# An encoder layer on eight cores: mixer A's keys and queries produced with channels on partitions, x in channel slices, and all of mixer A's row maxima under the value products

## The chip, the cores and the metric

The kernel runs on all 8 cores of one Trainium2 chip. The metric is the device time in microseconds of the slowest core. Each core holds a quarter of one of two sequences: it computes keys and values for all 1024 tokens of its sequence and queries, attention and the feed-forward part for 256 own tokens and one neighbour on each side (NQ = 258). There is no communication between cores.

## The reference, cut to what matters

```
hn = rmsnorm(x, g_attn);  proj = hn @ w_in          # 1024 -> 3*512 + 256 + 128 + 32
qa, ka, va, c_q, c_kv, k_rope = split(proj)
qa, ka = rope(qa), rope(ka)                         # 8 heads x 64
o_a = dilated_attention(qa, ka, va)                 # windows (128,1) (512,4) (2048,16), merged
qb  = rmsnorm(c_q, g_q_lora) @ w_uq;  kv = rmsnorm(c_kv, g_kv_lora) @ w_ukv
o_b = dense_attention(...)                          # 8 heads, 64 + 32 rotary, values 64
x   = x + concat(rmsnorm(o_a), rmsnorm(o_b)) @ w_o
u   = depthwise_conv(rmsnorm(x, g_ffn) @ w_up);  x = x + (silu(gate) * val) @ w_down
y   = rmsnorm(x, g_final)
```

Sequence 1024, width 1024, hidden width 2816, all in float32. The change touches the first half: from x to mixer A's queries, keys and values and to the low-rank query and key of mixer B.

## The kernel before, in words

**Precision.** Every product is made of three passes. Each operand is split into a high part (a cast to fp32r) and a low part (the difference), and TensorE adds hi x hi, lo x hi and hi x lo (`passes3`, L337). ScalarE makes the high parts, VectorE or GpSimd the low parts.

**The projection of x** is a list of jobs (`JOBS`, L64). A unit is a group of columns of `w_in`: `kc` (keys of heads 0 to 3 and the low-rank key with its rotary part, 416 columns), `k` (heads 4 to 7, 256), `cq` (low-rank query, 256), two `q`, two `v`. A job is a unit by a tile of 128 tokens: 8 tiles for keys and values, 3 for queries, 41 jobs in all. x stands as weights (channels by tokens), `w_in` streams, so a product has tokens on partitions; 24 matmuls of 416 or 256 columns each (L713). Jobs use four banks in turn. x comes transposed by token tiles of 512 KB (`load_x`); each is multiplied with the gain on GpSimd (L518), cast on ScalarE (L1006) and split on VectorE (L1302). w parts are split at L1000, L1297, L525. The factor 1/rms of a token is found from x's rows (`row_squares` on ScalarE, `rows_rrms` on VectorE) and is multiplied into the rotary tables and into the values when they leave PSUM.

**Rotation.** A key or query job (22 of the 41) is rotated on VectorE (`rotate`, L1327 to L1333), cast and copied on ScalarE (L1082, L1084), its low part made on GpSimd (L535), and the pair high and low of four heads is transposed on TensorE (`transpose_heads`, L673: four 128x128 transposes a job) and copied by ScalarE into `khl` (keys, high on 64 partitions and low on the other 64) or `qhh` (queries, high twice), L1025 and L1023. The queries' low part stays with tokens on partitions (`qlo_a`).

**Mixer A's maxima.** The softmax of a query needs its row maximum first (`max_scores`, L683: 128 queries against 1024 keys, two matmuls of 512 columns into one PSUM pair; `row_max`, L1363, adds the log of how many patterns reach the key and takes the maximum in one pass). There are 24 (8 heads x 3 query tiles). One follows each of the last 13 jobs (`EARLY_A`), eleven stand inside the attention (`STEP_A`: three in heads 1, 2 and 4, one in heads 3 and 5). The negated maximum enters the scores as one more row: `query_lo` (L697) transposes a head's low part with its maximum column, ScalarE copies it to `qlo` (L1029), and a row of -1 in `k2` subtracts it.

**What sets the order.** Everything is written out by hand: each engine has one program in fixed order, and semaphores with constant counts tie them. An instruction that waits holds up all behind it on its engine. SyncE issues all DMAs in one queue, and waits there too.

**After mixer A** the low-rank query, the low-rank key and the shared rotary key are transposed on TensorE (L811, L816, L820), split, and multiplied with the up-projections (`PREP`); then come mixer B's attention, the output projection and the feed-forward part.

Of the kernel before, what the change touches and what calls it, by code (L numbers as in the profile page):

```python
# [60 lines left out]
UNITS = (("kc", 0, COL + KVC, NT), ("k", 4, COL, NT), ("cq", 0, RQ, NQT), ("q", 0, COL, NQT), ("q", 4, COL, NQT),  # L61
         ("v", 0, COL, NT), ("v", 4, COL, NT))
W_BUF = (0, 1, 2, 3, 1, 2, 3)
JOBS = [(u, t) for u, unit in enumerate(UNITS) for t in range(unit[3])]  # L64
KIND = [UNITS[u][0] for u, t in JOBS]
LAST_JOB = [max(i for i, (u, t) in enumerate(JOBS) if u == v) for v in range(len(UNITS))]
U_OFF = [sum(UNITS[v][2] for v in range(u)) * NK for u in range(len(UNITS))]
ROTARY, LOW_RANK = ("kc", "k", "q"), ("kc", "cq")


def count_before(i, *kinds):
    return sum(k in kinds for k in KIND[:i])
# [14 lines left out]
FIRST_MAX = 28  # L87
N_EARLY_A = len(JOBS) - FIRST_MAX
EARLY_A = {FIRST_MAX + i: MAXIMA[i] for i in range(N_EARLY_A)}

N_STEP_A = (0, 3, 3, 1, 3, 1)
STEP_A = {h: MAXIMA[N_EARLY_A + sum(N_STEP_A[:h]):][:n] for h, n in enumerate(N_STEP_A)}
N_EARLY_B = 2 * NQT + 1
N_STEP_B = (2, 3, 3, 3, 3, 3)
STEP_B = {h: MAXIMA[N_EARLY_B + sum(N_STEP_B[:h]):][:n] for h, n in enumerate(N_STEP_B)}

# [23 lines left out]
def encoder_kernel(nc: bass.Bass, xt, xr, xres, w_in, w_uq, w_uk, w_uv, w_o, w_up, w_down, small, g_lora, g_final,  # L120
                   conv_wb, ident, sel, cos_a, sin_a, cos_b, sin_b, logc_t, logc_q, out):
    with ExitStack() as ctx:
# [9 lines left out]
        R_K, R_P, R_W, R_C, R_QA = 5, 69, 138.5, 178.5625, 191.75  # L132
# [10 lines left out]
        g_ffn, flags = smallt[:, 16:24], smallt[:, 24:26]  # L143
# [1510 lines left out]
```

## Time and profile before

| | us |
|---|---|
| three runs | 571.64, 570.34, 586.84; median 571.64 |
| the profiled execution, its own time | 570.54 |
| its span on the slowest core (core 3) | 568.8 |
| spans of the eight cores | 565.2 to 568.8 |
| TensorE matmul busy | 526.8 (93%) |
| VectorE, ScalarE, GpSimd busy | 366.0, 288.7, 246.8 |
| chain that ended last | TensorE 83%, VectorE 8% |

The span runs from the first to the last instruction; the execution's own time is 1.7 us more. Matmuls overlap their neighbours, so TensorE's price is the distance from one start to the next. "Idle before" is how long an engine stood in front of an instruction, and the name behind the arrow is who released it. Times of rows are microseconds from the span's start, means are ns.

### The profile page before, as it was taken

The numbers are of one execution on the slowest core, as the hardware profiler recorded it, in microseconds if no ns is written. First come the engines' busy times: TensorE is split into PE (matmuls) and PEld (weight loads), VectorE is DVE, ScalarE is ACT, GpSimd is POOL, SyncE is SP. The second block draws the span as 40 slices with busy tenths as digits, with TensorE's granted clock in tenths as the row PEclk, the third lists the DMA queues.
The fourth block names the chain that finished last, engine by engine and source line by source line (L and its number), as shares of the span: only waits on it lengthen the run. The fifth ranks groups of instructions, "written<-read, shape, count | busy, mean of one in ns | idle before, by whom it ended". The sixth has DMA issues, their size and how long they took to land.

```text
span 568.8 us, 8858 instructions; the slowest of 8 cores (565.2 to 568.8 us)
## 1 busy us (share of the span) xinstructions
PE 526.8 (93%) x3506; PEld 490.6 (86%) x3506; DVE 366.0 (64%) x505; ACT 288.7 (51%) x519; POOL 246.8 (43%) x166
## 2 busy tenths in 40 slices
PE   2899999999989999869999995979999999999993
PEld 2899999999978888657899995979999999999992
DVE  3564652553447865937355369996877787787774
ACT  4687443461124555627445563475465455456454
POOL 2663442341021513400003237457766766766752
PEclk9899999999998999969999997999999999999998
DMA  8980504221120000700300286034355355355411
GB/s 231 339 264 30 149 7 143 77 86 31 47 83 13 1 1 0 134 18 28 122 0 1 75 255 226 2 111 164 137 218 197 148 211 201 144 213 203 164 41 74
DMA packets 14992, 65.26 MB, mean 115 GB/s; under 512 B 1757, under 2 KB 2525, under 8 KB 11239
## 3 DMA queue, kind: packets, MB, share of 16 engines
q1 hardware_dynamic: 14951, 64.69, 33.9%
q8 instruction: 28, 0.46, 0.3%
q14 instruction: 13, 0.11, 0.0%
HBM read 61.51 MB, written 1.05 MB: 110 GB/s over the span
## 4 chain that ended last, share of the span: by engine, by line
PE 83%; DVE 8%; issue 4%; DMA 2%; ACT 2%; SPq 1%; ACTq 0%; DVEq 0%
PE pair L713 23%; PE pair L914 20%; PE pair L662 12%; PE pair L975 10%; PE pair L759 10%; PE pair L683 4%; DMA xtok<-in_xr 2%; PE pair L673 2%; DVE xg_lo L1502 1%; DVE on L1519 1%; DVE qf L1452 1%; PE pair L697 1%; DVE scaled L1467 1%; PE pair L736 1%; DVE at_lo L1302 0%
## 5 line engine op out<-in xcount | busy, mean ns | idle before, releaser
L713 PE MATMUL pair<-w_hi,at_hi 128*128 128x256 f32 (+1 forms) x328 | 101.2, 308 | 13.2 <-DVE w_lo L1297 11.2
L713 PE MATMUL pair<-w_hi,at_lo 128*128 128x256 f32 (+1 forms) x328 | 98.8, 301 | 0.0
L713 PE MATMUL pair<-w_lo,at_hi 128*128 128x256 f32 (+1 forms) x328 | 98.7, 301 | 0.0
L914 PE MATMUL pair<-xn_hi,wu_hi 128*128 128x258 f32 x336 | 95.4, 284 | 3.3 <-POOL xn_lo L639 1.8
L914 PE MATMUL pair<-xn_hi,wu_lo 128*128 128x258 f32 x336 | 95.3, 284 | 0.0
L914 PE MATMUL pair<-xn_lo,wu_hi 128*128 128x258 f32 x336 | 94.8, 282 | 0.0
L617 POOL TENSOR_TENSOR wu_lo<-wu_st,wu_hi 128x1024 fp32r<-128x1024 f32 x22 | 73.8, 3355 | 39.0 <-ACT wu_hi L1218 39.0
L713 PEld LDWEIGHTS pair<-w_hi,at_hi 128*128 128x128 f32 x328 | 63.9, 195 | 14.2 <-issue 11.2
L1482 DVE TENSOR_TENSOR wd_lo<-wd_st,wd_hi 128x1024 fp32r<-128x1024 f32 x22 | 68.4, 3111 | 2.2 <-ACT wd_hi L1222 1.7
L914 PEld LDWEIGHTS pair<-xn_hi,wu_hi 128*128 128x128 f32 x336 | 63.5, 189 | 5.0 <-issue 2.0
L713 PEld LDWEIGHTS pair<-w_lo,at_hi 128*128 128x128 f32 x328 | 63.9, 195 | 0.8
L914 PEld LDWEIGHTS pair<-xn_lo,wu_hi 128*128 128x128 f32 x336 | 63.6, 189 | 0.7
L713 PEld LDWEIGHTS pair<-w_hi,at_lo 128*128 128x128 f32 x328 | 63.7, 194 | 0.2
L914 PEld LDWEIGHTS pair<-xn_hi,wu_lo 128*128 128x128 f32 x336 | 63.4, 189 | 0.0
L1116 ACT ACTIVATE prob<-pair 128x516 f32<-128x516 f32 x64 | 37.5, 599 | 40.0 <-DVE pair L1393 22.4
L1276 ACT CAST hh<-hf 128x256 fp32r<-128x256 f32 x22 | 8.9, 406 | 79.6 <-POOL hf L648 79.6
L1365 DVE TENSOR_REDUCE qlo_b<-pair 128x1 f32<-128x1024 f32 (+1 forms) x24 | 29.2, 1219 | 29.8 <-PE pair L683 29.8
L573 POOL TENSOR_TENSOR o_t<-oh,rden 128x258 f32<-128x258 f32 x8 | 7.8, 980 | 89.8 <-DVE rden L1403 89.6
L1363 DVE CUSTOM_DVE_ANT_0 pair<-pair,log_q 128x1024 f32<-128x1024 f32 (+1 forms) x24 | 29.4, 1227 | 26.2 <-PE pair L683 26.2
L1218 ACT CAST wu_hi<-wu_st 128x2048 fp32r<-128x2048 f32 x22 | 41.8, 1901 | 0.0
L1530 DVE SCALAR_TENSOR_TENSOR conv<-pair,convt,conv 128x256 f32<-128x256 f32 x44 | 21.1, 480 | 31.4 <-ACT conv L1264 31.4
L648 POOL TENSOR_TENSOR hf<-conv,conv 128x256 f32<-128x256 f32 x22 | 35.8, 1628 | 3.5 <-ACT conv L1269 3.5
(220 smaller groups left out, 1306.3 us busy)
## 6 DMA issues: line engine op xcount, KB each, us to landing
wu_st<-in_w_up SPq DMA_DIRECT2D x22, 1024.0 KB, 6.7
wd_st<-in_w_down SPq DMA_DIRECT2D x22, 512.0 KB, 4.5
w_st<-in_w_in SPq DMA_DIRECT2D x12, 512.0 KB, 6.5
xst<-in_xt SPq DMA_DIRECT2D x8, 512.0 KB, 10.2
xtok<-in_xr SPq DMA_DIRECT2D x8, 512.0 KB, 6.8
wo_st<-in_w_o SPq DMA_DIRECT2D x4, 1024.0 KB, 7.8
w_st<-in_w_in SPq DMA_DIRECT2D x4, 416.0 KB, 7.9
kb_hi<-krt_hi SPq DMA_DIRECT2D x1, 1056.0 KB
```

The lines of the kernel that those rows point to most:

```text
L617: pool.tensor_tensor(wu_lo[j % 3][:, 1], wu_st[j % 3][:, 1], wu_hi[j % 3][:, 1].bitcast(F32), ALU.subtract).then_inc(s_ulv, 1)
L648: pool.tensor_tensor(hf[e][:], conv[e][0][:], conv[e][1][:], ALU.mult).then_inc(s_h, 1)
L662: mm = pe.matmul(dst, lhs, rhs, start=(m == 0), stop=(m == n - 1))
L713: mm = pe.matmul(dst, lhs, rhs, start=(k == 0 and m == 0), stop=(k == NK - 1 and m == 2))
L759: mm = pe.matmul(o_bank[:, 0:NQ], mx.values(h, c), prob[h % 2][:, c], start=(c == 0), stop=(c == NT - 1))
L914: mm = pe.matmul(dst, lhs, rhs, start=(k == 0 and m == 0), stop=(k == NK - 1 and m == 2))
L975: mm = pe.matmul(pair[3 - tt][:, c], lhs, rhs, start=(j == 0 and m == 0), stop=(j == NF - 1 and m == 2))
L1116: act.activation(prob[h % 2][:, c], st_pair(i), ACT.Exp).then_inc(s_p, 1)
L1218: act.copy(wu_hi[j % 3][:], wu_st[j % 3][:]).then_inc(s_uh, 1)
L1363: dve.tensor_tensor_reduce(sc, sc, log_q2[:] if t == NQT - 1 else log_q[:, t], 1.0, -3e38, ALU.add, ALU.max, to).then_inc(s_mx, 1)
L1365: dve.tensor_reduce(to, sc, AXX, ALU.max).then_inc(s_mx, 1)
L1482: dve.tensor_tensor(wd_lo[j % 3][:], wd_st[j % 3][:], wd_hi[j % 3][:].bitcast(F32), ALU.subtract).then_inc(s_dl, 1)
```

## The change

The projection is turned round for keys, queries and the low-rank query: `w_in` stands as weights (channels by 128 output channels), x streams, and the product has channels on partitions and tokens along the row.

- **Units** are now `k` (512 columns, 8 parts), `q` (512, 4 parts), `cq` (256), `x` (low-rank key, shared rotary key and head pair 0's values: 288 columns) and `y` (the other values: 384). Jobs: the keys of tokens 0 to 511, four blocks of 128 channels done together slice by slice as x and w land; four query blocks (258 tokens); four key blocks of tokens 512 to 1023; two low-rank query blocks; then `x` and `y` with tokens on partitions as before, 8 tiles each. 30 jobs of 24 matmuls.
- **x** is loaded in slices of 128 channels by 512 tokens (256 KB) into the place of its low part. ScalarE multiplies with the gain and casts in one pass (`x_hi`, L1097); the low part is one VectorE operation (`x_lo`, L1432), or, for five of the eight slices of the second half, two on GpSimd (L523, L525).
- **1/rms** must now lie along the row: VectorE writes it on diagonals (`diag`, in the place of `kl[1]`), TensorE spreads them with a matrix of ones (`spread_rrms`, L731, after the second query block and after the seventh key block), VectorE multiplies the tables (`scale_tables`). x's rows are squared later than before.
- **Rotation** exchanges channels, which are partitions now: one product of 128 partitions, four of 32 and a sum (L1467, L1470, L1482), 512 or 258 columns long. ScalarE then writes the high parts into `khl` (`keys_hi`, L1110, L1111), GpSimd makes the low part (`keys_lo`, L538), ScalarE puts it on the other 64 partitions (`keys_lo_stacked`, L1119); queries take four copies a pair (`queries_hi`, L1128). The 88 head transposes and six of the low-rank query are gone.
- **The low-rank query** is normalised with channels on partitions: squares on ScalarE, a sum over partitions on TensorE (L693, two fp32 matmuls after job x2), root, reciprocal and products; it is split before the attention.
- **Maxima.** All 24 stand in the projection, two in each job from the end of x3 to the middle of y7, against the values. The column of maxima is a tile of its own, `m_a`; `query_lo` transposes only that, and the queries' low part is made on GpSimd per head (`query_rows_lo`, L572). Odd heads use all 128 rows of `k2` and `qlo`, with zeros in the unused half.
- `v_a` and `v_b` have 3 column groups instead of 4 (one shared block of ones). Tiles are placed anew.

The core of the diff:

```diff
+UNITS = (("k", WA, 8), ("q", WA, 4), ("cq", RQ, 2), ("x", KVC + P, 2), ("y", WA - P, 2))
...
+JOBS = [("k", b, 0) for b in range(PAIRS)] + [("q", b, 0) for b in range(PAIRS)] + [("k", b, 1) for b in range(PAIRS)]
+JOBS += [("cq", b, 0) for b in range(2)] + [("x", t, 0) for t in range(NT)] + [("y", t, 0) for t in range(NT)]
...
+SLICES_DVE, SLICES_POOL = (0, 2, 4), (1, 3, 5, 6, 7)
...
-EARLY_A = {FIRST_MAX + i: MAXIMA[i] for i in range(N_EARLY_A)}
...
+FIRST_MAX = FIRST["x"] + 3
...
+            def spread_rrms(half):
+
+                pe.wait_ge(s_diag, 4 * half + 4)
+                if half:
+                    pe.wait_ge(s_rot, PAIRS + 1)
+                to = bank(7 if half == 0 else 4)
+                for t in range(4):
+                    mm = pe.matmul(to[:, t * P:(t + 1) * P], ones, diag[:, t], start=True, stop=True)
+                mm.then_inc(s_rr, 1)
...
+            for k in range(NK):
+                pe.wait_ge(s_xlo, k + 1)
+                w_ready(U_K, k)
+                for b in range(PAIRS):
+                    mm = add_slice(bank(b), k, channel_passes(U_K, k, b, halves[0]))
...
+                    if n == 0:
+
+                        pe.wait_ge(s_khl, 2 * PAIRS)
...
+                        if a == 0:
+                            on_pool = k in SLICES_POOL
+                            pe.wait_ge(s_xlo_p if on_pool else s_xlo, SLICES_POOL.index(k) + 1 if on_pool else NK + SLICES_DVE.index(k) + 1)
...
+            def keys_hi(n):
+
+                b, c = n % PAIRS, halves[n // PAIRS]
+                act.wait_ge(s_kr, n + 1 if n < PAIRS else n + PAIRS + 1)
+                act.copy(khl[:, 2 * b + 1, c], kf[n % 2][:])
+                act.copy(khl[0:HA, 2 * b, c], kf[n % 2][0:HA]).then_inc(s_khi, 1)
+
+            def keys_lo_stacked(n):
...
+                act.wait_ge(s_kl, n + 1)
...
+            act.wait_ge(s_rr, 1)
+            act.copy(r_row[:], bank(7)[:, 0:NQ]).then_inc(s_rrow, 1)
+            for k in range(4):
+                x_hi(1, k)
+            keys_hi(0)
+            for k in range(4, NK):
+                x_hi(1, k)
+            row_squares(4)
+            keys_hi(1)
+            row_squares(5)
+            keys_lo_stacked(0)
+            row_squares(6)
+            keys_hi(2)
+            row_squares(7)
+            keys_lo_stacked(1)
+            for part in range(2):
+                w_hi_split(U_CQ, part)
+            keys_hi(3)
+            keys_lo_stacked(2)
+            queries_hi(0)
+            for part in range(2):
+                w_hi_split(U_X, part)
+            queries_hi(1)
+            keys_lo_stacked(3)
+            queries_hi(2)
+            queries_hi(3)
+            keys_hi(4)
+            values_out(FIRST["x"])
+            keys_hi(5)
+            keys_lo_stacked(4)
+            values_out(FIRST["x"] + 1)
+            act.wait_ge(s_c1, 2)
+            act.activation(cq_sq[:], cq[:], ACT.Square).then_inc(s_css, 1)
+            keys_hi(6)
+            keys_lo_stacked(5)
+            w_hi_split(U_Y, 0)
+            values_out(FIRST["x"] + 2)
+            keys_hi(7)
+            keys_lo_stacked(6)
+            w_hi_split(U_Y, 1)
+            act.wait_ge(s_cs, 1)
+            act.activation(cq_sd[:], bank(4)[:, 0:NQ], ACT.Sqrt, bias=eps[:, 0:1], scale=1.0 / RQ).then_inc(s_csd, 1)
+            keys_lo_stacked(7)
...
+                if t == 4:
+                    dve.wait_ge(s_rr, 1)
+                    dve.wait_ge(s_khl, PAIRS)
                 dve.reciprocal(rs[:, t:t + 1], sd[:, t:t + 1]).then_inc(s_rs, 1)
+                dve.wait_ge(s_rs, t + 1)
+                dve.tensor_scalar(diag[:, t % 4], idn[:], rs[:, t:t + 1], None, ALU.mult).then_inc(s_diag, 1)
...
+                dve.scalar_tensor_tensor(ra[:, 0:n], src, scale, cos, ALU.mult, ALU.mult)
+                for to, take in ((0, 1), (1, 0), (2, 3), (3, 2)):
+                    to, take = slice(to * ROT, (to + 1) * ROT), slice(take * ROT, (take + 1) * ROT)
+                    op = dve.scalar_tensor_tensor(rb[to, 0:n], src[take], scale, sin[to], ALU.mult, ALU.mult)
+                op.then_inc(s_rot, 1)
...
+            for n, (h, t) in enumerate(MAXIMA_A):
+                if n == 0:
+                    dve.wait_ge(s_mq, 16)
...
+                if n == 2:
+                    dve.wait_ge(s_pads, 5)
+                    query_rank_lo()
+                if n == 2 * (FIRST["y"] + 2 - FIRST_MAX):
+                    key_rank_norm()
+                row_max(MixerA, h, t)
```

On VectorE, at the first key jobs of the second half; `pair` is a PSUM pair of banks, `kr` and `kf` the rotated keys. Before, between two splits:

```order
L1327 TENSOR_TENSOR ra<-pair,cosa 128x256
L1328 TENSOR_TENSOR rb<-pair,sina 128x4x32
L1329 TENSOR_TENSOR rb<-pair,sina 128x4x32
L1333 TENSOR_TENSOR kr_78<-ra,rb 128x256
L1327 TENSOR_TENSOR ra<-pair,cosa 128x256
L1328 TENSOR_TENSOR rb<-pair,sina 128x4x32
L1329 TENSOR_TENSOR rb<-pair,sina 128x4x32
L1333 TENSOR_TENSOR kr_79<-ra,rb 128x256
```

and now, from the tables' scaling:

```order
L1454 TENSOR_TENSOR cosa<-pair,cosa 128x512
L1455 TENSOR_TENSOR sina<-pair,sina 128x512
L1467 SCALAR_TENSOR_TENSOR ra<-pair,cosa 128x512
L1470 SCALAR_TENSOR_TENSOR rb<-pair,sina 32x512 x4
L1482 TENSOR_TENSOR kf_84<-ra,rb 128x512
L1432 SCALAR_TENSOR_TENSOR at_lo<-at_st,smallt,at_hi 128x512 x2
L1467 SCALAR_TENSOR_TENSOR ra<-pair,cosa 128x512
L1470 SCALAR_TENSOR_TENSOR rb<-pair,sina 32x512 x4
L1482 TENSOR_TENSOR kf_85<-ra,rb 128x512
L1432 SCALAR_TENSOR_TENSOR at_lo<-at_st,smallt,at_hi 128x512
```

A rotation had four operations of 128 or 256 columns, it has six of 512; the x splits of slices 0, 2 and 4 stand between rotations 0, 1 and 2.

On ScalarE, from the spread factor (`r_row`) to the fourth row block's squares; `kf` is the rotated key, `khl` the stacked one:

```order
L1176 COPY r_row<-pair 128x258
L1097 ACTIVATE at_hi<-at_st,smallt 128x512 x4
L1110 CAST khl<-kf_84 128x512
L1111 CAST khl<-kf_84 64x512
L1097 ACTIVATE at_hi<-at_st,smallt 128x512 x4
L1102 ACTIVATE xtok_78,ss<-xtok_78 128x1024
L1104 ACTIVATE sd<-ss,eps 128x1
```

Before, while x came in, one token tile's work on ScalarE read:

```order
L1056 ACTIVATE cosa<-cosa,rs 128x64
L1057 ACTIVATE sina<-sina,rs 128x64
L1063 ACTIVATE crkv<-pair,rs 128x160
L1025 CAST khl<-pair 128x4x128
L1006 CAST at_hi<-xst_73 128x8x128
L1084 CAST ktok_82<-kr_78 128x4x64
L1011 ACTIVATE xtok_76,ss<-xtok_76 128x1024
L1013 ACTIVATE sd<-ss,eps 128x1
```

What moved: the copy of the spread factor stands ahead of x's second half, and its slices 4 to 7 stand behind the casts of rotation 0; before, a tile of x (`at_hi`) stood between the copies of one job and the cast of the next.

On TensorE, at the end of the projection; `m_a` holds the maxima. Before:

```order
L713 MATMUL pair<-w_lo_66,at_hi 128x256
L713 MATMUL pair<-w_hi_70,at_lo 128x256
L683 MATMUL pair<-khl,qhh 128x512 x2
L662 MATMUL pair<-qhh,khl 128x258
L662 MATMUL pair<-qlo_first,k_108 128x258
L662 MATMUL pair<-qhh,khl 128x258
```

and now:

```order
L752 MATMUL pair<-w_lo_76,at_hi 128x384
L752 MATMUL pair<-w_hi_64,at_lo 128x384
L721 MATMUL pair<-idn,m_a 65x128 x3
L693 MATMUL pair<-qhh,khl 128x258
L693 MATMUL pair<-qlo_first,k_113 128x258
L693 MATMUL pair<-qhh,khl 128x258
```

The transposes of head 0's maxima stand between the last value job and the first scores; before, a maximum stood there.

## Rows read from the trace of the kernel before

**Rows 1.** Busy us by stretch: PE, PEld, DVE, ACT, POOL, then clock, DMA.

```profile
11.25:165.10 153.85, 151.92 (x1101) 148.89 (x1101) 75.31 (x153) 72.74 (x159) 55.56 (x42) 0.99 0.36 114
165.10:225.40 60.30, 57.93 (x328) 50.79 (x327) 43.28 (x67) 31.45 (x61) 19.70 (x16) 0.97 0.07 23
```

**Rows 2.** What TensorE waited for: us in total, times, longest.

```profile
PE pair L713 <- DVE w_lo L1297: 11.2, 1, 11.2
...
PE pair L713 <- DVE at_lo L1302: 1.9, 1, 1.9
```

**Rows 3.** TensorE timeline: start, duration, line, operation, count, idle before.

```profile
16.59 0.55 PE L713 MATMUL pair<-w_hi,at_hi 128*128 128x416 f32 x1
16.93 0.55 PE L713 MATMUL pair<-w_lo,at_hi 128*128 128x416 f32 x1
...
20.74 0.69 PE L713 MATMUL pair<-w_hi,at_hi 128*128 128x416 f32 x1 [1.93 <-DVE at_lo L1302]
...
41.26 0.35 PE L713 MATMUL pair<-w_hi,at_lo 128*128 128x416 f32 x1
41.45 0.60 PE L673 MATMUL pair<-idn,ktok 128*128 128x128 f32 x4
...
42.07 0.35 PE L713 MATMUL pair<-w_lo,at_hi 128*128 128x416 f32 x1
```

**Rows 4.** TensorE timeline: 256 columns, and a maximum between two jobs.

```profile
62.74 0.28 PE L713 MATMUL pair<-w_lo,at_hi 128*128 128x256 f32 x1
62.86 0.28 PE L713 MATMUL pair<-w_hi,at_lo 128*128 128x256 f32 x1
...
138.01 0.63 PE L683 MATMUL pair<-khl,qhh 128*128 128x512 f32 x2
138.47 0.28 PE L713 MATMUL pair<-w_hi,at_hi 128*128 128x256 f32 x1
```

**Rows 5.** VectorE and ScalarE timelines at the start: what the DMA released.

```profile
6.24 0.69 DVE L1370 TENSOR_TENSOR xst<-xst,smallt 128x512 f32<-128x512 f32 x1 [6.24 <-DMA xst<-in_xt]
...
12.67 0.89 ACT L1000 CAST w_hi<-w_st 128x832 fp32r<-128x832 f32 x1 [0.69 <-DMA w_st<-in_w_in]
```

**Rows 6.** ScalarE timeline: squares of a row block, and casts.

```profile
31.02 1.05 ACT L1011 ACTIVATE xtok<-xtok 128x1024 f32<-128x1024 f32 x1
...
32.40 0.34 ACT L1056 ACTIVATE cosa<-cosa,rs 128x64 f32<-128x64 f32 x1
...
112.98 0.62 ACT L1082 CAST ktok<-kr 128x512 fp32r<-128x512 f32 x1 [0.29 <-DVE kr L1333]
113.51 1.04 ACT L1000 CAST w_hi<-w_st 128x1024 fp32r<-128x1024 f32 x1
```

**Rows 7.** VectorE: a group (busy us, mean ns), and two stretches of its timeline.

```profile
L1532 DVE SCALAR_TENSOR_TENSOR conv<-pair,convt,conv 128x256 f32<-128x256 f32 x44 | 21.3, 484 | 1.6
...
121.94 2.19 DVE L1344 SCALAR_TENSOR_TENSOR crkv<-crkv,rs,glora 128x128 f32<-128x128 f32 x8
...
239.19 2.60 DVE L1439 TENSOR_TENSOR kb_lo<-pair,kb_hi 64x512 fp32r<-64x512 f32 x4
```

**Rows 8.** GpSimd groups: busy us, mean ns.

```profile
L578 POOL TENSOR_TENSOR uv_lo<-uv_st,uv_hi 128x512 fp32r<-128x512 f32 x1 | 1.3, 1274 | 0.0
...
L539 POOL TENSOR_SCALAR cosq<-cosa 128x192 f32<-128x192 f32 x1 | 0.7, 690 | 0.0
```

**Rows 9.** TensorE and VectorE timelines: the last early maximum.

```profile
164.63 0.62 PE L683 MATMUL pair<-khl,qhh 128*128 128x512 f32 x2
...
165.29 1.23 DVE L1363 CUSTOM_DVE_ANT_0 pair<-pair,log_q 128x1024 f32<-128x1024 f32 x1 [2.05 <-PE pair L683]
```

**Rows 10.** TensorE timeline: transposes of the low-rank query.

```profile
218.91 0.82 PE L811 MATMUL pair<-idn,crq 128*128 128x128 f32 x6
```

**Rows 11.** GpSimd and VectorE timelines: a split beside a rotation.

```profile
102.67 2.49 POOL L525 TENSOR_TENSOR w_lo<-w_st,w_hi 128x1024 fp32r<-128x1024 f32 x1 [1.15 <-ACT w_hi L1000]
...
103.67 1.78 DVE L1333 TENSOR_TENSOR kr<-ra,rb 128x256 f32<-128x256 f32 x1
```

More of the change, by code:

```diff
@@ new lines, in _ @@
+            sp.dma_start(selt[:], sel).then_inc(s_const, 16)
+            for t in range(3):
+                load_rows(t)
+            load_tables(0)
+            load_rows(3)
+            for k in range(NK):
+                load_x(1, k)
+            for t in range(4, NT):
+                load_rows(t)
+            load_tables(1)
+            sp.dma_start(convt[:], conv_wb).then_inc(s_const, 16)
+            sp.wait_ge(s_prod, 2 * PAIRS)
+            for u in (U_CQ, U_X):
+                for part in range(UNITS[u][2]):
+                    load_w(u, part)
@@ new lines, in _ @@
+            sp.wait_ge(s_prod, FIRST["x"])
+            for part in range(UNITS[U_Y][2]):
+                load_w(U_Y, part)
+            sp.wait_ge(s_kr, N_ROPE)
+            sp.dma_start(log_q[:], logc_q[:, 0:NQT - 1]).then_inc(s_mq, 16)
+            sp.wait_ge(s_khl, 2 * PAIRS)
+            for table, values in ((cosb, cos_b), (sinb, sin_b)):
+                sp.dma_start(table[:], values).then_inc(s_tabl[1], 16)
+            sp.wait_ge(s_prod, FIRST["y"])
+            sp.dma_start(log_q2[:], logc_q[0:Q_TILES[2][1], NQT - 1]).then_inc(s_mq, 16)
@@ new lines, in _ @@
+            for k in SLICES_POOL:
+                x_lo(k)
+            keys_lo(0)
+            pool.wait_ge(s_rr, 1)
+            keys_lo(1)
+            keys_lo(2)
+            for part in range(2):
+                w_lo_split(U_CQ, part)
+            keys_lo(3)
+            for part in range(2):
+                w_lo_split(U_X, part)
+            for n in range(PAIRS, 2 * PAIRS):
+                keys_lo(n)
+            for part in range(2):
+                w_lo_split(U_Y, part)
+            pool.wait_ge(s_prod, FIRST["x"])
@@ new lines, in w_k, with channel_passes, add_slice @@
+            def w_k(tiles, u, k):
+                size = tiles[u][0].shape[1]
+                return tiles[u][k // size][:, k % size]
+            def channel_passes(u, k, b, c):
+                ch = slice(b * P, (b + 1) * P)
+                return passes3(w_hi[u][:, k, ch], w_k(w_lo, u, k)[:, ch], at_hi[:, k, c], at_lo[:, k, c])
+            def add_slice(dst, k, passes):
+                for m, (lhs, rhs) in enumerate(passes):
+                    mm = pe.matmul(dst, lhs, rhs, start=(k == 0 and m == 0), stop=(k == NK - 1 and m == 2))
+                return mm
@@ new lines, in _ @@
+            act.wait_ge(s_small, 16)
+            for k in range(NK):
+                x_hi(0, k)
+                w_hi_split(U_K, k)
+            for part in range(UNITS[U_Q][2]):
+                w_hi_split(U_Q, part)
+            for t in range(4):
+                row_squares(t)
+            act.wait_ge(s_rr, 1)
[5 more added lines that the diff above has]
+                x_hi(1, k)
```

850 lines of the change are left out of this document (435 added, 415 removed).

## The prediction

> **What bounds the kernel now.** I read the stages first (busy time by stretch), then TensorE's waits, then its timeline, then the helpers' timelines. The projection of x ends at 165.1, and between 11.25 and 165.1 TensorE is busy for 151.9 of 153.9 us; in mixer A's attention for 57.9 of 60.3 [rows 1]. It waits long only for its first operands, 11.2 us, and once 1.9 us for an x tile [rows 2]. So TensorE's own stream sets the end, and its price is read from the distance of starts, not from the busy times, which overlap: 0.19 us for a matmul of 416 columns, and four transposes with their gaps cost 42.07 - 41.45 - 0.19 = 0.43 us [rows 3]; 0.12 us for 256 columns, 0.46 us for a pair of 512, so 0.23 each [rows 4]. 288 and 384 columns lie on the line between: 0.133 and 0.175. The 416-column matmul takes 0.34 us in the first 6 us of work [rows 3], where TensorE runs at 1.2 GHz after standing idle, not at 2.4.
>
> The sum checks: 8 jobs x 24 x 0.19 = 36.5; 33 jobs x 24 x 0.12 = 95.0; 22 groups of transposes x 0.43 = 9.5; 13 maxima x 0.46 = 6.0; together 147.0. The wait of 1.9 and 26 matmuls at the low clock (17 from 11.25 on, 9 from 20.74 on, x 0.16 = 4.1) bring 153.0 of the window's 153.9.
>
> **TensorE's stream after the change.** Keys: 8 jobs x 24 x 0.23 = 44.2. Queries and low-rank query: 6 x 24 x 0.12 = 17.3. The x jobs (288 columns): 25.5, the y jobs (384): 33.6. Total 120.6 for 131.5, a gain of 10.9. The 22 groups of transposes go: 9.5. New are two spreads of the RMS factors (four fp32 matmuls of 128 columns each, which run in two passes; I take 1.0 a spread, between one group of transposes, 0.43, and four matmuls of 512, 0.92, with the waits of a turn) and the low-rank square sum, 0.9. The 11 maxima that leave the attention cost 11 x 0.46 = 5.1 here and give 5.1 back there: nothing, as both stages are TensorE's.
>
> **The start.** Before, TensorE needs a whole x tile, scaled, split, and a weight part of 416 KB. The tile's 512 KB are seen at 6.24, and 4 x 416 KB more at 12.67: 0.26 MB per us [rows 5]. Now the first slice is 256 KB of x (half a tile, so about 1 us sooner, 5.3) and 256 KB of w (6.2), then a cast on ScalarE (0.62, [rows 6]) and a difference on VectorE (0.7, [rows 7]). TensorE starts at about 7.7 for 11.25; 7.0 and 9.5 are the bounds. Each later slice lands 1.6 to 2.0 us after the last one, against 12 x 0.23 = 2.8 us of matmuls: the wait of 1.9 goes. Fourteen matmuls at the low clock cost 14 x 0.2 = 2.8 for 4.1.
>
> Without any wait the stage would end at 7.7 + 120.6 + 2.0 + 0.9 + 24 x 0.46 + 2.8 = 145.0, which is 20.1 sooner.
>
> **What is late next.** The helpers now stand in chains between TensorE's jobs. Prices: ScalarE 0.53 from one 512-column cast to the next, 0.95 to 1.0 for 1024, 1.38 for one row block of squares with its root (31.02 to 32.40) [rows 6]. With a per-partition factor I add 0.08 (0.61). VectorE: a three-operand operation of 256 columns takes 0.48, eight of 128 columns 2.19, so 1.04 ns per column and a start every 0.67 us at 512; a 64x512 difference starts every 0.64 [rows 7]. One rotation of 512 columns is 5 such (I take it that 32 partitions cost what 128 do, as the length of the row sets the time), a turn of 0.13, and the sum: 4.2 us; of 258 columns 2.6. GpSimd: 1.27 for a 512-column difference; 0.69 for a scaling of 192 columns [rows 8], so between 0.75 and 1.7 at 512; I take 1.2, near the difference, hence 2.5 per x slice.
>
> (a) Key job 8, the first of the second half. Keys' first half ends at 32.7, two query jobs 38.5, first spread 39.5. VectorE scales the tables until 41.4 and ends rotation 0 at 45.6. ScalarE copies the factor row (40.0), scales x slices 0 to 3 (42.5), and then stands in front of keys_hi(0) until 45.6; slices 5, 6 and 7 come at 48.0 to 49.3, and GpSimd ends them at 48.0 + 3 x 2.5 = 55.5. TensorE was ready at 45.2 and is done with job 8 at 56.2 for 50.8: 5.4 us.
>
> (b) The second spread. It needs the roots of rows 4 to 7, whose diagonals lie in kl[1], so VectorE waits for keys_lo_stacked(3). ScalarE's queue from 49.3: squares 50.7; keys_hi(1) 52.2; squares 53.6; keys_lo(0), which GpSimd can do only after slice 7 (56.8), 57.9; squares 59.3; keys_hi(2) 60.4; squares 61.8; stacked(1) 62.8; two weight parts 64.8; keys_hi(3) 65.8; stacked(2) 66.9; queries 68.2; two parts 70.4; queries 71.7; stacked(3) 72.8. The diagonals follow at 74.7. TensorE has done jobs 9 and 10 at 56.2 + 11.1 + 2.0 (clock) = 69.3: it waits 5.4.
>
> (c) The first maximum needs all keys. From the last low-rank query job VectorE owes three rotations (0.5 + 12.6), ScalarE then a keys_hi, a stack, a weight part of 1536 columns, a root and the last stack: 18.2 us. TensorE has x0 to x3 and the square sum, 13.7: a wait of 4.5.
>
> (d) The first maxima stand behind the low-rank query's norm and its low part on VectorE: 1.0 + 1.6. The keys' rank norm (eight operations of [rows 7], about 3.7 in all) lies between maxima 13 and 14. TensorE may issue a maximum only 1.9 to 2.0 us after the one before (164.63 to 165.29 + 1.23, [rows 9]), its turn is 2.1 in x jobs and 2.6 in y jobs, so the rest is hidden and this one costs 1.9.
>
> Each of the first three waits drops the clock. Before, a wait of 1.9 us cost nine slow matmuls, 1.4 us; I take 2.0 each, 6.0 in all. Waits and clock: 5.4 + 5.4 + 4.5 + 2.6 + 1.9 + 6.0 = 25.8.
>
> **Beyond the stage.** Before, the first scores follow the last maximum at once, as head 0's query part was made early; now transposes and a copy stand before them: +0.9. The six low-rank transposes (0.8) and a gap behind them go from the end of mixer A [rows 10]: -0.9. The wait for the shared keys' DMA after it and all later stages keep their instructions.
>
> **Sum.** -20.1 + 25.8 - 5.1 + 0.9 - 0.9 = +0.6. On the profiled execution's 570.5 (span 568.8 and 1.7 around it) this is 571.1; the median of the runs lies 1.1 above that execution, which is within what runs differ by, so I forecast 571. The unknown ends: GpSimd's slice 1.9 to 3.6 us moves (a) by -2 to +5; the lock below moves (b) and (c) by 0 to +6; the clock 1.4 to 2.8 a wait, -2 to +3; the start -0.7 to +1.8.
>
> **A rule against the change.** GpSimd's difference at 102.67 lasts 2.49 us, and VectorE's sum of 256 columns at 103.67, which takes 0.42 alone, lasts until 105.45, just past GpSimd's end; the rotation's products, read from PSUM, never stretch [rows 11]. So the sums and x splits of the new chain can lose up to GpSimd's rest. The Trainium skill, "SBUF — State Buffer", section "SBUF: two separate sides", says that the port pair which the two share is locked for a whole instruction and the loser fully blocks, also where a VectorE operation has two SBUF inputs. By that rule, the trace agrees.
>
> **The rivals.** Helpers keep up (0.30). For it: ScalarE is busy for 72.7 and VectorE for 75.3 of 153.9 us before [rows 1]. Against: what counts here are chains, not shares. All waits gone: 571.1 - 25.8 = 545; half: 558. It counts as faster once more than 11.4 of the 25.8 is gone.
> The lock and GpSimd decide (0.20), slower. At 3.6 us a slice, slice 7 is done at 48.0 + 10.8 = 58.8 (+3.3); each of two rotations ahead of (b) and three ahead of (c) loses up to 1.3 behind a 512-column difference (+6.5), and one clock drop more (+2): 583. It decides from some 2.9 us a slice together with 1 us lost at each sum; below that it stays within 2%.
> The maxima are not hidden (0.05 of the middle case): if their turn is 2.4 and not 2.0, the nine under x jobs add 3 us: 574.
>
> **Chances.** Within 2% (about what a measurement of this kernel can tell from no change) 0.50, faster 0.30, slower 0.20. The likeliest case alone spans 563 to 580; with the neighbours the range is 552 to 583.
>
> **What would show it.** First matmul at 7 to 9.5 us; waits of TensorE for GpSimd's at_lo (3 to 9 us), for the diagonals on VectorE (3 to 8), for the keys' casts ahead of the first maximum (3 to 7); last job's end near 171; attention of mixer A about 4 us shorter. No such waits, and an end near 145 to 155, would prove me wrong on the fast side; an end past 180 on the slow side.

## The result: 2.0% slower, 582 us where 571 was forecast

The changed kernel takes 582.8 us in the profiled execution (span 581.0) and 582.2 in another; the kernel before takes 570.5 (span 568.8). Executions in which some cores show a lower granted clock are left out of the comparisons, but for a few that the ratios of two later versions take in, whose spans are therefore read on the other cores too. The ratio is 1.020 (1.017 to 1.023). The forecast of 571 us, within 2%, was wrong: the sum gave +0.6 us and 12.2 came. The time lies just under the 583 of the slower rival, at the end of the range.

TensorE by stretch in the changed kernel, on its slowest core (columns as in [rows 1]: the stretch and its length, busy time of TensorE, its weight loads, VectorE, ScalarE, GpSimd, then the granted clock and the DMA). The stretches are the first half of the keys; up to TensorE's arrival at the second spread; up to the first maximum; up to the end of the last job; attention of mixer A to its last denominator:

```profile
7.96:32.72 24.76, 24.76 (x97) 20.19 (x97) 14.97 (x20) 14.49 (x21) 0.00 (x0) 1.00 0.99 289
32.72:71.75 39.03, 33.09 (x177) 27.52 (x175) 28.71 (x46) 26.93 (x50) 23.12 (x15) 0.91 0.72 204
71.75:114.13 42.38, 28.95 (x180) 27.10 (x181) 29.01 (x51) 23.88 (x47) 14.94 (x9) 0.87 0.19 62
114.13:180.70 66.57, 62.18 (x338) 58.76 (x339) 39.14 (x65) 12.76 (x42) 9.65 (x11) 0.93 0.07 22
182.05:238.44 56.39, 53.86 (x300) 47.20 (x300) 27.61 (x42) 30.80 (x59) 21.09 (x23) 0.94 0.08 25
```

Where [rows 1] had 151.9 busy of 153.9 us, TensorE now stands idle for 5.9 us in the second stretch and 13.4 in the third, and no helper is busy for more than 74% of either. The waits, beside those of [rows 2]:

```profile
PE pair L731 <- DVE kl L1444: 8.8, 2, 8.0
PE pair L752 <- DVE w_lo L1427: 8.0, 1, 8.0
...
PE pair L706 <- ACT khl L1119: 5.4, 1, 5.4
PE pair L752 <- DVE at_lo L1432: 4.4, 2, 3.3
PE pair L706 <- DVE m_a L1537: 4.4, 3, 1.6
...
PE pair L752 <- POOL at_lo L525: 0.7, 1, 0.7
```

L731 is a spread (kl holds the diagonals), L752 a product, L706 a maximum. The waits of a letter, (a) to (e), are those of the prediction: (a) key job 8, (b) the second spread, (c) the first maximum, (d) the two maxima behind it, (e) the keys' norm. The same waits in TensorE's timeline (start, duration, operation, idle time before it):

```profile
7.96 0.77 PE L752 MATMUL pair<-at_hi,w_hi 128*128 128x512 f32 x1 [7.96 <-DVE w_lo L1427]
...
32.72 0.28 PE L752 MATMUL pair<-at_hi,w_hi 128*128 128x258 f32 x1
...
39.44 1.13 PE L731 MATMUL pair<-kl,selt 128*128 128x128 f32 x8 [0.81 <-DVE kl L1444]
...
47.50 0.47 PE L752 MATMUL pair<-at_hi,w_hi 128*128 128x512 f32 x1 [1.13 <-DVE at_lo L1432]
...
54.04 0.50 PE L752 MATMUL pair<-at_hi,w_hi 128*128 128x512 f32 x1 [3.28 <-DVE at_lo L1432]
...
58.09 0.80 PE L752 MATMUL pair<-at_hi,w_hi 128*128 128x512 f32 x1 [0.72 <-POOL at_lo L525]
...
79.74 2.08 PE L731 MATMUL pair<-kl,selt 128*128 128x128 f32 x8 [7.99 <-DVE kl L1444]
...
114.13 1.22 PE L706 MATMUL pair<-khl,qhh 128*128 128x512 f32 x2 [5.44 <-ACT khl L1119]
...
119.86 1.22 PE L706 MATMUL pair<-khl,qhh 128*128 128x512 f32 x2 [1.63 <-DVE m_a L1537]
```

The first matmul starts at 7.96 and the first half of the keys ends at 32.72, where 7.7 and 32.7 were forecast. All that is lost comes behind that. The largest wait, (b), ended when ScalarE had stacked the fourth key block and VectorE had then written the diagonals:

```profile
75.61 1.25 ACT L1119 CAST khl<-kl 64x512 fp32r<-64x512 f32 x2
```
```profile
76.99 0.16 DVE L1442 RECIPROCAL rs<-sd 128x1 f32<-128x1 f32 x1 [3.62 <-ACT khl L1119]
77.19 1.32 DVE L1444 TENSOR_SCALAR kl<-idn,rs 128x128 f32<-128x128 f32 x1
```

The first scores start at 182.05 (165.35 before, so 16.7 later), attention to its last denominator takes 56.39 (60.09 before, 3.7 shorter), the rest 0.8 less: the span is 12.2 longer.

### The profile page after: what moved, and what is told of

It is laid out like the page before. It is cut to its first block, busy times and chain, and to the rows that moved or that the text cites. A ratio compares the mean times of both kernels' runs of the same rounds, so it can differ in the third digit from the quotient of the medians.

```text
span 581.0 us, 8132 instructions; the slowest of 8 cores (576.4 to 581.0 us)
## 1 busy us (share of the span) xinstructions
PE 517.8 (89%) x3168; PEld 470.7 (81%) x3168; DVE 384.8 (66%) x506; ACT 293.7 (51%) x518; POOL 241.0 (41%) x163
## 4 chain that ended last, share of the span: by engine, by line
PE 67%; DVE 12%; ACT 8%; DMA 5%; issue 5%; POOL 2%; SPq 1%; ACTq 0%; DVEq 0%; POOLq 0%
PE pair L1006 20%; PE pair L693 12%; PE pair L1067 10%; PE pair L850 10%; PE pair L752 9%; PE pair L706 4%; DMA xtok<-in_xr 2%; DMA at_st<-in_xt 2%; ACT w_hi L1091 1%; DVE rb L1470 1%; ACT khl L1119 1%; DVE xg_lo L1693 1%; DMA w_st<-in_w_in 1%; DVE on L1710 1%; DVE qf L1643 1%
## 5 line engine op out<-in xcount | busy, mean ns | idle before, releaser
L648 POOL TENSOR_TENSOR wu_lo<-wu_st,wu_hi 128x1024 fp32r<-128x1024 f32 x22 | 73.8, 3353 | 39.1 <-ACT wu_hi L1349 39.1
L1249 ACT ACTIVATE prob<-pair 128x516 f32<-128x516 f32 x64 | 37.5, 600 | 36.6 <-DVE pair L1586 19.1
L752 PE MATMUL pair<-at_hi,w_hi 128*128 128x512 f32 (+1 forms) x112 | 42.4, 379 | 13.1 <-DVE w_lo L1427 8.0
L752 PE MATMUL pair<-w_hi,at_hi 128*128 128x288 f32 (+1 forms) x128 | 41.7, 326 | 0.0
L752 PE MATMUL pair<-at_lo,w_hi 128*128 128x512 f32 (+1 forms) x112 | 41.6, 372 | 0.0
L752 PE MATMUL pair<-w_lo,at_hi 128*128 128x288 f32 (+1 forms) x128 | 41.5, 324 | 0.0
L752 PE MATMUL pair<-at_hi,w_lo 128*128 128x512 f32 (+1 forms) x112 | 41.4, 369 | 0.0
L752 PE MATMUL pair<-w_hi,at_lo 128*128 128x288 f32 (+1 forms) x128 | 41.3, 323 | 0.0
L752 PEld LDWEIGHTS pair<-at_hi,w_hi 128*128 128x128 f32 x112 | 23.1, 206 | 17.8 <-issue 9.2
```

What stands on the lines that cost most here:

```text
L648: pool.tensor_tensor(wu_lo[j % 3][:, 1], wu_st[j % 3][:, 1], wu_hi[j % 3][:, 1].bitcast(F32), ALU.subtract).then_inc(s_ulv, 1)
L752: mm = pe.matmul(dst, lhs, rhs, start=(k == 0 and m == 0), stop=(k == NK - 1 and m == 2))
L1249: act.activation(prob[h % 2][:, c], st_pair(i), ACT.Exp).then_inc(s_p, 1)
```

## The experiments

Two theories stood against each other. A: TensorE's waits are the loss, each with the low clock behind it, and they add. B: a helper's chain is the bound, above all VectorE's twelve rotations, and a wait that is removed comes back at the next one. All times are set against the changed kernel's 582 us and its ratio of 1.020 to the kernel before.

**The second spread.** The diagonals of rows 4 to 7 lay in a key buffer and so waited for the fourth stacked key block.

```diff
+        diag2 = place("diag2", [P, 4, P], F32, 199.5)
...
-                    dve.wait_ge(s_rr, 1)
-                    dve.wait_ge(s_khl, PAIRS)
+                    dve.wait_ge(s_prod, 2 * PAIRS)
...
             rotate(3)
+            for t in range(4, NT):
+                rows_rrms(t)
             rotate(4)
             rotate(5)
-            for t in range(4, NT):
-                rows_rrms(t)
```

> The diagonals of rows 4 to 7 get a space of their own and are made before the query rotations instead of behind the fourth stacked key block, so the second spread should be ready near 67 us and TensorE should not wait for it (it waited 8.0 us at 71.7). Theory A, the waits add: TensorE gets the wait back with its clock drop, 8.0 + 2.1 + 1.0, so about 571.7 us. Theory B, VectorE's chain of rotations is the bound and a wait that is removed moves on to the first maximum: the chain itself gains the 3.6 us in which VectorE stood idle at 73.4 and about 3 us behind it, the first maximum comes at 107 to 108 instead of 114.1 with a wait of 5 or more ahead of it, so about 576 us. Rival: VectorE simply stalls elsewhere and nothing is gained, 583.

Measured: 571.6 to 573.3 us, ratio 1.004 (1.002 to 1.006), where theory A had named 571.7. The spread started at 71.94 with no wait, the first maximum at 104.32 instead of 114.13, the first scores at 172.19 instead of 182.05. The wait in front of the first maximum did not take over what was removed:

```profile
PE pair L707 <- ACT khl L1120: 6.3, 1, 6.3
PE pair L753 <- DVE at_lo L1433: 4.4, 2, 3.3
PE pair L707 <- DVE m_a L1537: 4.4, 3, 1.6
```

Its chain starts at the low-rank query's jobs, whose products VectorE scales before it rotates key block 9, and that came forward with TensorE. It is 6.3 for 5.4 because VectorE, busy with key block 8 until 84.9, got to the scaling 0.8 us behind the start of x0 (84.12), where in the changed kernel it had stood waiting. So the edit, a space of their own for the diagonals and with it an earlier place in VectorE's queue, took back 10 us: the wait of 8.0, a spread at the low clock (1.7 for 0.9 us), and slow matmuls behind it.

**Key job 8.** Five x slices to VectorE, three to GpSimd, and ScalarE casts all eight ahead of the first keys.

```diff
-SLICES_DVE, SLICES_POOL = (0, 2, 4), (1, 3, 5, 6, 7)
+SLICES_DVE, SLICES_POOL = (1, 2, 4, 5, 7), (0, 3, 6)
...
+            x_hi(1, 0)
+            x_hi(1, 1)
             act.wait_ge(s_rr, 1)
             act.copy(r_row[:], bank(7)[:, 0:NQ]).then_inc(s_rrow, 1)
-            for k in range(4):
+            for k in range(2, NK):
                 x_hi(1, k)
             keys_hi(0)
-            for k in range(4, NK):
-                x_hi(1, k)
...
```

> The second half of x is split five slices on VectorE and three on GpSimd (0, 3, 6) and ScalarE casts all eight before it turns to the first keys, so key job 8 should lose most of its 5.1 us of waits and 3.1 us of slow clock. Theory A (the waits add): TensorE is 7 us ahead from then on, 575.5 us. Theory B (VectorE's chain is the bound): the second spread comes when VectorE and ScalarE let it, TensorE waits for it 7 us longer than the 8.0 it did, and the whole stays at 581 to 584 us.

Measured: 580.6 us (one execution). Job 8's waits were down to 2.1 us, and the wait at the second spread had grown:

```profile
PE pair L731 <- DVE kl L1444: 13.6, 2, 10.8
...
PE pair L706 <- ACT khl L1119: 5.4, 1, 5.4
PE pair L752 <- DVE rb L1470: 2.1, 2, 2.0
```

The spread came at 79.28 (79.74). The first spread came 1.4 us later here, so the distance between the two is the better measure: 38.4 us for 40.3, and over the eight cores 37.5 to 39.1 for 40.2 to 40.3. Of the 5.1 us of waits at job 8 some 2 got through, the rest was spent in front of the spread. So theory B holds for most of it: what job 8 gives back is mostly lost again as long as (b) stands behind it. Both edits together:

> The early diagonals and the five x slices on VectorE together, run again on another day of the chip. If the gain at key job 8 was lost in the slices' run only because the spread stood behind the fourth stacked key block, it now gets through: 572.9 less 5 to 7, so 566 to 568 us. If VectorE's chain is the bound, the wait at the first maximum grows by what is gained and the time stays at 571 to 573.

Measured: 571.4 to 573.7 us in four executions, and 579.9 in the profiled one, which the ratio takes in: 1.007 (1.002 to 1.013), no better than the diagonals alone. On core 3, whose span was 568.7, TensorE stood 2.5 us for a bank at 53.18, behind VectorE's rotation of key block 1; it started the second spread at 66.49, and then stood 3.25 us in front of the first low-rank query job, which waits for the scaled tables, behind VectorE's query rotations. With (b) gone, VectorE's queue is next.

**What made the second spread late.** Three candidates: VectorE's rotations, GpSimd's slices, the order of the queues. First shorter rotations, which leave out the exchange of the two rotary halves:

```diff
-    for to, take in ((0, 1), (1, 0), (2, 3), (3, 2)):
-        op = dve.scalar_tensor_tensor(rb[to, 0:n], src[take], scale, sin[to], ALU.mult, ALU.mult)
-    op.then_inc(s_rot, 1)
+    dve.scalar_tensor_tensor(rb[:, 0:n], src, scale, sin, ALU.mult, ALU.mult).then_inc(s_rot, 1)
```

> Leaves out the exchange of the two rotary halves: the sine product is one operation over 128 rows instead of four over 32, everything else as it was. VectorE loses 2.1 us in each key rotation and 1.3 in each query rotation, 22 us in all. Theory B (VectorE's chain sets the waits): the wait of 8.0 at the second spread and that of 5.4 at the first maximum shrink to under 2 each with their clock drops, about 565 us. Theory A' (ScalarE's queue and GpSimd's slices set them): the spread still waits for the fourth stacked key block, which ScalarE reaches at 73 or later, and the gain is 5 us or less, 578 us or more.

Measured: 579.8 and 579.9 us, ratio 1.017 (1.013 to 1.021). VectorE was busy for 361.1 us instead of 384.8, and the spread started at 79.98, 40.2 us behind the first: VectorE stood from 66.5 to 77.42 waiting for the stacked block. The wait in front of the first maximum fell only from 5.4 to 4.1.

```profile
76.04 1.25 ACT L1119 CAST khl<-kl 64x512 fp32r<-64x512 f32 x2
```
```profile
77.42 0.16 DVE L1442 RECIPROCAL rs<-sd 128x1 f32<-128x1 f32 x1 [10.89 <-ACT khl L1119]
```

Then shorter slices on GpSimd, which leaves out their scaling:

> The changed kernel, whose GpSimd leaves out the scaling of its five x slices (the low parts are then x less the rounded scaled x), so a slice costs it 1.3 us instead of 2.9. Theory: GpSimd's five slices hold up the stacking of key block 0, and with it ScalarE's whole queue up to the fourth stacked block that the second spread waits for; slices end near 50 instead of 58, the stacking starts 5 us or more sooner, the spread comes near 75 instead of 79.7 and the whole takes 576 to 578 us. Rival: ScalarE's own work and VectorE's rotations lead to the fourth stacked block just as late; key job 8 waits 3 us less but the spread stays within 1 us of 79.7, and the whole at 581 to 583.

Measured: 580.0 and 581.3 us, ratio 1.016 (1.013 to 1.019). On core 7 GpSimd was done with the slices at 55.1 and the spread came at 79.08, 38.0 us behind the first spread instead of 40.3; over the eight cores it was 36.5 to 38.8 us. So the slices hold 1.5 to 3.8 us of the 8, between theory and rival. Last the order alone:

```diff
-            for part in range(2):
-                w_hi_split(U_CQ, part)
+            w_hi_split(U_CQ, 0)
             keys_hi(3)
             keys_lo_stacked(2)
+            w_hi_split(U_CQ, 1)
+            keys_lo_stacked(3)
             queries_hi(0)
             for part in range(2):
                 w_hi_split(U_X, part)
             queries_hi(1)
-            keys_lo_stacked(3)
...
-            for part in range(2):
-                w_lo_split(U_CQ, part)
+            w_lo_split(U_CQ, 0)
             keys_lo(3)
+            w_lo_split(U_CQ, 1)
```

> The changed kernel with the fourth stacked key block earlier: on ScalarE it stands behind the first part of the low-rank query's weights instead of behind both parts, two query blocks and the x weights, and GpSimd makes its low part between the two weight parts. Neither VectorE's rotations nor GpSimd's slices are touched, and the diagonals keep their place. If the order of the two queues is what made the second spread late, ScalarE ends the block at 72 instead of 76.9, VectorE goes on to the diagonals when its second query rotation ends at 73.4, the spread comes 3.5 to 4.5 us sooner against the first spread (40.3 us after it in the changed kernel) and the whole takes 578 to 579 us. If something else holds it up, the distance stays above 39 us and the time at 581 to 583.

Measured: 577.2 to 578.3 us, ratio 1.012 (1.010 to 1.014). The spread came 35.5 us behind the first one (35.4 to 35.7 over the cores). ScalarE:

```profile
69.86 1.05 ACT L1091 CAST w_hi<-w_st 128x1024 fp32r<-128x1024 f32 x1
71.47 1.25 ACT L1119 CAST khl<-kl 64x512 fp32r<-64x512 f32 x2 [0.56 <-POOL kl L538]
```

Order it was, for 4.8 us of the distance: VectorE began the diagonals 3.7 us sooner after the first spread, and the first of them took 0.29 us instead of 1.32, no longer beside GpSimd's weight part (73.05 to 78.42 in the changed kernel). A wait of 4.3 us is left at the spread. It ends with VectorE, which reached the diagonals at 73.95 straight from its query rotations.

**Behind the first maximum.** In the changed kernel VectorE's two operations of the low-rank query's norm lasted 3.85 us beside GpSimd's weight part (6.85 us for two parts), as the sum of [rows 11] did beside a smaller part:

```profile
112.84 1.77 DVE L1494 RECIPROCAL cq_sd<-cq_sd 128x258 f32<-128x258 f32 x1 [4.50 <-ACT cq_sd L1216]
114.64 3.85 DVE L1498 SCALAR_TENSOR_TENSOR cq<-cq,smallt,cq_sd 128x258 f32<-128x258 f32 x2
118.52 1.23 DVE L1537 CUSTOM_DVE_ANT_0 pair<-pair,log_q 128x1024 f32<-128x1024 f32 x1
```
```profile
110.95 6.85 POOL L530 TENSOR_TENSOR w_lo<-w_st,w_hi 128x1536 fp32r<-128x1536 f32 x2
```

> GpSimd splits the last weights only after the low-rank query is normalised, and ScalarE stacks the last keys and copies the low-rank query's high part ahead of a weight part and of an x job's eviction. If the 3.45 us of VectorE's operation at 114.64 is the lock beside GpSimd's 6.85 us, it falls to 0.5, and the waits of 1.6 and 1.35 us behind the first two maxima go with the second clock drop (1.1), and the first maximum comes 1.3 us sooner: 577.5 us. If the operation is slow for a reason of its own, it stays above 2 us and the time stays within 1.5 us of 582.

Measured: 577.5 to 578.4 us, ratio 1.014 (1.011 to 1.016). The same two operations:

```profile
113.11 0.89 DVE L1498 SCALAR_TENSOR_TENSOR cq<-cq,smallt,cq_sd 128x258 f32<-128x258 f32 x2
...
118.07 3.52 DVE L1503 TENSOR_TENSOR cq_lo<-cq,cq_hi 128x516 fp32r<-128x516 f32 x1
```

0.89 for 3.85: an operation of VectorE with two inputs in SBUF is held up by GpSimd's difference beside it. That is the lock. It then caught the next such operation on VectorE, now 3.52 us for 0.70; the maxima, which read their scores from PSUM, kept their 1.23. From the second spread to the first scores it took 99.2 us, for 102.3 in the changed kernel. Another 1.6 us came behind the first scores, but that part differs by as much between the other runs (397.4 to 399.0 us) and is not explained. ScalarE's order alone:

> Half of the third experiment: only ScalarE's order is changed (last stacked keys ahead of the last weight part, the low-rank query's high part ahead of x4's eviction); GpSimd's last weights stay beside the low-rank query's norm. The two together took 4.4 us off. If the lock is the larger part, the norm's first operation stays near 3.4 us and the time falls by 1.5 to 2, to 580.5; if the order is the larger part, the time falls by 3 or more, to 579 or less.

Measured: 582.7 and 583.5 us; in the latter, whose trace this is, the first spread was 2.4 us late. So its time decides nothing, and the stretch from the second spread to the first scores is read instead: 100.9 us, where the changed kernel takes 102.3 and the edit before 99.2. That is 1.4 by the order and 1.8 by the lock, from one trace each. The two of the norm took 5.02 there. Then two queues' order in front of the first maximum, on top of the early diagonals (with the low-rank query's high part ahead of an eviction, as in the two before):

```diff
+            rotate(9)
             query_rank_scaled(0)
             query_rank_scaled(1)
-            rotate(9)
...
+            keys_lo_stacked(7)
-            w_hi_split(U_Y, 1)
             act.wait_ge(s_cs, 1)
             act.activation(cq_sd[:], bank(4)[:, 0:NQ], ACT.Sqrt, bias=eps[:, 0:1], scale=1.0 / RQ).then_inc(s_csd, 1)
-            keys_lo_stacked(7)
+            w_hi_split(U_Y, 1)
```

> Early diagonals and the two queues in another order (key rotation 9 ahead of the low-rank query's scaling; the last keys stacked ahead of the root, which waits for TensorE, and of a weight part; the low-rank query's high part ahead of an eviction), run again. If the wait of 6.3 us at the first maximum is a matter of order, it falls to 3 or less: 568 to 569 us. If it is the length of three rotations, it falls by less than 1.5: 571.5 or more.

Measured: 570.9 to 573.1, ratio 1.003 (1.000 to 1.005): within 1 us of the early diagonals alone. The wait fell from 6.3 to 4.5, not to 3, and the next one, for VectorE, rose from 1.6 to 3.4: neither guess held, and the time did not move.

**Everything together.** The first version:

> All together, with three more moves: the second spread stands behind key job 11 and in another order of banks so that no job waits for the tables; the first maximum stands under x5 instead of x3 (three maxima of even heads go back into the attention); GpSimd's last weights follow the low-rank query's low part. Theory (the loss sits in the waits and their clock drops, 23.7 + 9.1 us in the changed kernel, of which some 10 stay at the start and at job 8): 556 us, below the kernel before. Rival: with TensorE earlier, VectorE's queue of rotations is late for the first maximum all the same, and it waits 5 us or more there: 562.

It has no time to compare: 588.9 us and more, on a chip where the kernel before took 582.4 and more. The same holds for first runs of the two versions above, early diagonals with the slices (579.8 to 595.4) and with the order (594.8 to 606.5). Its trace, on core 5, showed a new stretch: three of the four diagonals, operations of 0.29 us, took 2.2, 2.2 and 1.1, the first two beside GpSimd's weight parts (66.44 to 71.62), the third beside a key's low part.

```profile
67.13 2.22 DVE L1447 TENSOR_SCALAR diag<-idn,rs 128x128 f32<-128x128 f32 x1
69.28 0.15 DVE L1445 RECIPROCAL rs<-sd 128x1 f32<-128x1 f32 x1
69.46 2.24 DVE L1447 TENSOR_SCALAR diag<-idn,rs 128x128 f32<-128x128 f32 x1
```

The next version moves three of them away:

> As the kernel with everything together, and four more moves: a fourth buffer for the rows of x, so that row block 3 is loaded without waiting for the first squares; the diagonals of rows 4 to 6 ahead of the fourth rotation, away from GpSimd's weights, beside which each of them took 2.2 us; the square sum behind x3; the last keys stacked ahead of an eviction. Theory (the waits and clock drops are the loss, and they are matters of order and space): the waits between the start and the last job fall from 23.7 to under 8 us, the first scores start near 158 instead of 182 us, and the whole takes 558 to 560 us, 2% under the kernel before. Rival: VectorE's rotations end no sooner than 103 us, the first maximum waits 5 us or more under x5, and the whole takes 564 or more.

> The kernel with everything together again, for runs with both dies undisturbed: 560 to 562 us, 1.5% under the kernel before; the waits between start and last job 13 us instead of 24 and one clock drop of 1.7 us at job 8 instead of three drops.

Measured: 561.0, 562.0 and 564.0 us in the first run's fastest executions and 563.2 in the second's, 569 to 571 in most. The ratios, which take in some of the latter, are 0.992 (0.984 to 0.999) and 0.995 (0.990 to 1.000), so by the executions a gain of some 1% is likely but 2% is not shown. The cores of one execution, by die:

```profile
die 0 (median of its cores): 567.3 us, clock 0.924
die 1 (median of its cores): 557.8 us, clock 0.977
```

On the second die the span is 557.8 us, for 567.7 and 566.7 on the dies of the kernel before: 9 to 10 us less. On its core 5 the first scores start at 158.7 us, 23 sooner than in the changed kernel, and beside the start's 8.4 some 11 us of waits are left up to then, where under 8 was expected and the changed kernel had 23.8. Among them:

```profile
PE pair L762 <- DVE rb L1481: 3.4, 4, 1.8
PE pair L716 <- DVE m_a L1548: 3.2, 4, 1.4
PE pair L741 <- DVE kl L1455: 2.5, 1, 2.5
...
PE pair L716 <- ACT khl L1131: 1.1, 1, 1.1
```

The rival's 5 us in front of the first maximum did not come: it starts at 103.1, under x5, after 1.1. The theory was right in kind, not in size: it named 558 to 560 us, and 561 was reached in the best execution.

## Why the forecast was wrong

**The unstalled stream was nearly right.** First matmul 7.96 for 7.7, 3.3 us ahead of [rows 2]; first half of the keys done at 32.7 for 32.7; 24 x 0.23 a key job; a spread 0.9 for 1.0; the x turn 2.12 for 2.06, the y turn 2.56 for 2.56. The last job's end, 180.7, less 23.8 us of waits and some 9.8 of slow clock gives 147 for the 145.0 of the sum. So about 18 of the 20 us that the layout was to give are there.

**The step that failed is "what is late next": the term of 25.8 us for waits and clock measured some 33.6.** The waits came to 23.8 us for 19.8, the clock to some 9.8 for 6.0. All five waits (a) to (e) came, each where it was put. The prices of (b), (c) and (d) were low, (b) most of all, and so was that of the clock. By stretches, forecast and measured: from the end of the first keys to TensorE's arrival at the second spread 36.6 and 39.0 us; wait (b) 5.4 and 8.0; from there to the first maximum 32.4 and 34.4; from there to the end of the last job 63.9 and 66.6. That is 2.4 + 2.6 + 2.0 + 2.7 = 9.7 us too little, and the last job ended at 180.7 for 171. Of the 9.7, 4.0 are waits, 3.8 clock and 1.9 the stream.

- (a) 5.4, measured 5.1 named (1.13 + 3.28 + 0.72). GpSimd's slice took 2.9 us for 2.5 (its scaling 1.57 for the 1.2 taken from [rows 8]), and slice 7 came at 58.04 for 55.5, which set the end of job 8 as forecast. On the way there TensorE waited most for VectorE's slice 4, which I had left out: it stood behind rotation 1 until 53.25. The first spread waited 0.8 more, as row block 3 landed at 37.3, its load queued behind the first squares. The run with the slices moved shows that little of this set the end: 2 us at the spread.
- (b) 5.4, measured 8.0, with the slow spread and the slow matmuls 10. This is the largest single term. I had walked ScalarE's queue to the right instruction, at 72.8, and it ended at 76.9: the four query copies took 1.67 us for 1.3, twice; block 0 was stacked by 60.6, for 57.9. The first diagonal then took 1.32 us for 0.29 beside GpSimd's weight part. What I did not ask is why the spread should wait for a stacked key block at all: only the buffer bound the two. The early diagonals undid that and got back all 10 us.
- (c) 4.5, measured 5.4.
- (d) 2.6, measured 1.6 + 1.4; the lock, priced at 0 to 6 us for (b) and (c), took 1.8 here and 1.0 at the first diagonal.
- (e) 1.9, measured 1.6: maxima 153.19 and 157.33 stand 4.14 apart, for a turn of 2.56.

**The clock.** I priced three drops at 2.0 us. There were three before the last job ended, and each cost more. The granted clock fell to 0.50 at about 55, just after TensorE had started again behind the 3.28 us of job 8, and rose at 62; it fell at about 75.6, inside the 8.0 us, and rose at 85.8; it fell at about 113, at the end of the 5.4 us, and rose only at 123.4. This last stretch takes in the first two maxima: behind 114.13 twelve matmuls ran slow, then came the wait of 1.63 us, and behind 119.86 ten more. From the distances of starts, with the slow spread and the slow pairs of maxima, the three cost some 9.8 us: 3.8 more. Over the span of core 3, the slowest in both kernels, the granted clock fell from 0.971 to 0.953.

**Beyond the stage.** The attention, with the six low-rank transposes moved out of it, became shorter by 3.7 us, not by the 6.0 of the sum (the prediction's list of signs had said about 4). Before, it held waits of 1.0, 1.0 and 0.3 us and 3.5 us at the low clock. Now it holds five waits of 0.35 to 0.75 us, four of them for ScalarE's probabilities and queries, and 6.8 us at the low clock behind 184.33. By the distances of starts that is about 1 of the 2.3 us; the cause of the rest stays open, and no run tried it alone. It adds 2.3 us to the miss, and later stages took 0.8 off.

**The rivals.** "The lock and GpSimd decide" named 583 us and the time was 582.8, but for another reason. Its point of decision was 2.9 us a slice together with 1 us lost at each sum; the slice was 2.9, the sums lost 1.4 in one case, 1.0 in another and 0.6 in a third. Slices of 1.3 us gained 1.5 to 3.8 us up to the spread, and the lock cost 1.8 and 1.0. The order of ScalarE's and GpSimd's queues (4.8 us) and one buffer that two things shared (10 us) weighed more. That the rival's number fits is luck. "Helpers keep up" failed in this kernel at 545 to 558, yet the last version came to 561. The list of unknown ends lay mostly on the slow side (+5, +6, +3 and +1.8 against -2, 0, -2 and -0.7), while the forecast took each near its low end.

**On the page weighed ahead.** The rows at 114.64 (3.85 us) and 113.11 of the later split (0.89) show the lock on operations with two inputs in SBUF. The Trainium skill, "SBUF — State Buffer", section "Who interferes with whom", adds that `tensor_scalar` can enter a mode that takes the port pair shared with GpSimd, and can then contend with it. The diagonals, `tensor_scalar` operations with one SBUF tensor as input, agree: 2.2 us for 0.29 beside GpSimd's differences.

## What to carry to other kernels

A shared buffer is a dependence: before pricing a wait, ask whether data or only space makes it, since here 2 KB a partition for the diagonals, and the earlier place that it allowed, took 10 us off. Waits in a row do not simply add up; what counts is the last gate before TensorE's next milestone, so removing (a) alone gave some 2 us and removing (b) alone 10. When work moves from a full engine to helpers that are then 60 to 74% busy, the order in each helper's queue is part of the change: put what TensorE waits for ahead of what is needed 20 us later.

## What was not expected of the hardware

- One-input GpSimd scaling of 128x512 took 1.56 us, longer than the two-input difference at 1.27.
- Operations of 0.29 us on VectorE took 2.2, 2.2 and 1.1 us in turn beside three differences of GpSimd: short operations in a row can each lose, one to each operation of the neighbour.
- The granted clock reads 1.00 from the first matmul at 7.96 on, yet the first 14 matmuls start 0.43 us apart and the later ones 0.23.
- The clock can stay down across two waits: it read 0.50 from 113 to 123.4 us, over a wait's end, twelve matmuls, a second wait of 1.63 us and ten matmuls more.
